# Holding back two weight blocks of the second layer until the first layer's last expert rows are stored

## What was changed

SP waits, before it issues the third block of layer 1, until both store semaphores show all 32 experts of layer 0 stored. The fourth block is issued after the third, so it waits too. Nothing else differs.

```diff
@@ -760,6 +760,9 @@
                 for at, (dst, src, wait, arrived) in enumerate(blocks[l]):
                     if wait:
                         sp.wait_ge(*wait)
+                    if l and at == 2:
+                        for j in range(2):
+                            sp.wait_ge(ys_stored[j], stored_before(l))
                     if l and at == 4:
                         for t in range(4):
                             sp.wait_ge(yg_full[t], 32 * l)
```

## The computation

```python
for l in range(DEPTH):
    mod = jax.nn.silu(c) @ w_mod[l] + b_mod[l]          # w_mod[l] is 1024 x 6144
    sh1, sc1, ga1, sh2, sc2, ga2 = jnp.split(mod[:, None, :], 6, axis=-1)
    ...
    h = rms_norm(x, norm1_g[l]) * (1 + sc1) + sh1        # the same for the context tokens
    ...
    y, yc = token_mixer(h, hc, cos, sin, w_in[l], ...)
    x = x + ga1 * y
    h2 = rms_norm(x, norm2_g[l]) * (1 + sc2) + sh2
    ...
    f = moe_ffn(tokens, w_router, router_bias, e_gate[l], e_up[l], e_down[l])
    x = x + ga2 * f[:B * S].reshape(B, S, D)
```

## Baseline

| | |
|---|---|
| time, median of 3 runs (all) | 2550.67 us (2550.67, 2557.13, 2549.64) |
| profiled execution, its time / its span | 2551.83 us / 2550.3 us |
| PE, DVE, ACT busy, share of the span | 94%, 38%, 18% |
| DMA, mean over the span | 236 GB/s |
| one block of `w_mod` in the ring | 2048 KB |
| the four layer 1 blocks of `w_mod`, issue to landing, min/median/max | 16.3 / 19.1 / 22.5 us |
| DMAs on the expert output rows in DRAM, issue to landing, min/median/max | 5.3 / 8.1 / 36.7 us |
| first / last of the eight output fetches issued | at 1445.97 / 1454.73 us |
| fifth block of layer 1 issued (all fetches landed) | at 1462.03 us |
| transposes of layer 1 begin on PE | at 1480.13 us |

### One profiled run, no edit

One profiled execution on the slowest core, in us unless ns is written; L12 is line 12 of the kernel. 1 busy time (PEld: TensorE's weight loads), 2 busy tenths in 40 slices (PEclk: granted clock), 3 DMA queues, 4 the chain that ended last, 5 costly groups with the idle time before them and its releaser, 6 DMA issues.

```text
span 2550.3 us, 35643 instructions
## 1 busy us (share of the span) xinstructions
PE 2399.9 (94%) x13956; PEld 1327.2 (52%) x13957; DVE 967.4 (38%) x2253; ACT 467.7 (18%) x975; POOL 199.1 (8%) x366
## 2 busy tenths in 40 slices
PE   6999999999998989998888799999999899999998
PEld 2445545454444457644444355567676555554553
DVE  2236546366575342211221242436458531111111
ACT  2023222222222011000000122223223111111111
POOL 3000001000000011111111100000000011010000
PEclk9999999999999989999999899999999989999999
DMA  9111117043334469999999942123466779999996
GB/s 315 67 66 66 50 65 245 17 141 104 109 107 144 165 240 388 400 407 409 404 411 420 344 128 98 66 103 92 160 185 198 264 287 415 418 421 419 419 418 271
DMA packets 124739, 602.31 MB, mean 236 GB/s; under 512 B 13425, under 2 KB 18225, under 8 KB 100881
## 3 DMA queue, kind: packets, MB, share of 16 engines
q1 hardware_dynamic: 105874, 558.14, 56.8%
q0 software_dynamic: 18752, 42.62, 5.5%
HBM read 592.87 MB, written 23.76 MB: 242 GB/s over the span
## 4 chain that ended last, share of the span: by engine, by line
PE 74%; DMA 15%; DVE 6%; issue 2%; ACT 1%; SPq 1%; POOL 0%; DVEq 0%; POOLq 0%; ACTq 0%
PE bank L1659 13%; PE bank L1513 11%; PE bank L1933 11%; DMA ring<-in_e_gate_dram 7%; PE bank L1503 7%; DMA ring<-in_e_down_dram 4%; PE bank L1672 4%; PE bank L1978 3%; PE bank L1941 3%; PE bank L1830 2%; PE score_banks L1708 2%; PE turned_banks L1718 2%; PE bank L1732 2%; PE score_banks L1978 2%; PE bank L1924 2%
## 5 line engine op out<-in xcount | busy, mean ns | idle before, releaser
L1933 PE MATMUL bank<-ring,scr 128*64 128x256 f32 x3456 | 418.6, 393 | 35.9 <-DMA ring<-in_e_gate_dram 25.8
L1933 PEld LDWEIGHTS bank<-ring,scr 128*64 128x64 f32 x3456 | 238.8, 136 | 212.9 <-DMA ring<-in_e_gate_dram 41.1
L1659 PE MATMUL bank<-HT,ring 128*128 128x512 f32 (+1 forms) x1024 | 340.9, 488 | 0.8 <-ACT scr L1182 0.4
L1513 PE MATMUL bank<-ring,HT 128*128 128x512 f32 (+1 forms) x800 | 295.4, 526 | 0.0
L1659 PEld LDWEIGHTS bank<-HT,ring 128*128 128x128 f32 x1024 | 190.9, 190 | 123.9 <-issue 111.6
L1513 PEld LDWEIGHTS bank<-ring,HT 128*128 128x128 f32 x800 | 149.4, 190 | 132.4 <-issue 126.4
L1503 PE MATMUL bank<-HT,ring 128*128 128x512 f32 (+1 forms) x512 | 196.5, 543 | 2.7 <-DMA ring<-in_w_in_dram 1.7
L1503 PEld LDWEIGHTS bank<-HT,ring 128*128 128x128 f32 x512 | 97.3, 192 | 92.8 <-issue 89.2
L1453 ACT ACTIVATE scr<-bank 128x256 f32<-128x256 f32 (+1 forms) x64 | 25.0, 390 | 648.1 <-PE bank L1933 570.7
L1182 ACT ACTIVATE ring<-bank 128x512 f32<-128x512 f32 (+1 forms) x122 | 62.2, 521 | 412.0 <-PE bank L1659 212.7
L2847 DVE COPY scr<-bank 128x256 f32<-128x256 f32 x56 | 23.8, 425 | 261.2 <-PE bank L1970 261.2
(11 more groups left out here) (327 smaller groups left out, 2625.1 us busy)
## 6 DMA issues: line engine op xcount, KB each, us to landing
ring<-in_e_down_dram SPq DMA_DIRECT2D x64, 2048.0 KB, 20.9
ring<-in_e_up_dram SPq DMA_DIRECT2D x62, 2048.0 KB, 22.7
ring<-in_e_gate_dram SPq DMA_DIRECT2D x62, 2048.0 KB, 21.8
ring<-in_w_in_dram SPq DMA_DIRECT2D x34, 2048.0 KB, 7.8
ring<-in_w_mod_dram SPq DMA_DIRECT2D x32, 1024.0 KB, 5.2
ring<-in_w_mod_dram SPq DMA_DIRECT2D x8, 2048.0 KB, 18.9
ys<-consts POOLq DMA_DIRECT2D x1, 10240.0 KB, 36.7
ring<-in_w_branch_dram SPq DMA_DIRECT2D x4, 2048.0 KB, 8.1
```

The source lines that it names most:

```text
L1513: m = pe.matmul(bank[:, 0:width], HT[:, k, t * P:t * P + P], w[:, k, 0:width], start=k == 0, stop=k == KT_D - 1)
L1659: m = pe.matmul(bank[:, 0:NQ], w[:, k, (ft % 4) * P:(ft % 4) * P + P], HT[:, k, 0:NQ], start=k == 0, stop=k == KT_D - 1)
L1933: m = pe.matmul(ps[bank][hf * HALF:hf * HALF + HALF, 0:256], XTv[:, k, :], w[:, k, :].rearrange("p (n q) -> p n q", q=4)[:, :, 2 * hf:2 * ...
```

## Measured

Change in run time: +0.38%.

The changed kernel takes 2562.8 us, median of 7 runs (2554.63 to 2565.19); the kernel before took 2550.67 us in the same comparison, median of 7 (2549.55 to 2557.13). The ratio is 1.0038, 95% interval 1.0028 to 1.0048, or 9.7 us of 2550.67 us (7.1 to 12.2). The two medians differ by more, 12.1 us, as single executions of either kernel spread over 8 to 11 us; the means of the same seven differ by 9.7 us. The changed kernel is slower. The profiled execution took 2560.34 us, its span is 2558.7 us.

The account below looks back on a forecast made before the run. Between the layers a chain of store, first-tile fetches and additions to X was taken to bound the kernel. Additions ending 12 us late, less about a microsecond for better sharing, gave 2561 us (2553.5 to 2566), slower with chance 0.74.

Parts of the forecast that it names:

- The bytes: After the last expert store, 8.4 MB of blocks and fetches move at 388 GB/s in 21.6 us; block 3 lands about 1466 us.
- The way from block 3 to X: ACT evicts block 3's partial sums before scaling the second tile: scaling at 1470 us, additions end at 1483 us, not 1471.
- The store's gain: The last expert's row store lands in 5.3 us, not 6.85 us, so it and the fetches come about 1.5 us earlier.
- Nothing later gives this back: After layer 1's additions and PE's idle matmuls, both about 12 us late, PE is the limit, so the loss stays.
- queues that share better: Blocks and fetches might share the DMA engines better, taking about a microsecond off the 12 us delay of the additions.
- The rival: Blocks outcompete fetches, block 3 is there by 1455 us, the store's 1.5 us remain: 2549 us; within 0.3% had chance 0.23.

## Looking back

### Why the prediction was right, and where its steps were off

The forecast was 2561 us (2553.5 to 2566) and slower; measured were 2562.8 us against 2550.67 us, and 2560.4 us by the ratio of 1.0038. The path to the loss was forecast rightly in the main; two of its numbers came so close because errors cancelled.

The main cause of the loss: held back until the last expert's rows are stored, the third and fourth weight block (block 2 and block 3) load one behind the other while the eight fetches of expert outputs use the same DMA engines. So PE gets block 3 at 1465.31 us instead of 1454.17 us. ACT evicts that block's partial sums ahead of scaling the second token tile, and so the additions to X of every tile but the first, and all of layer 1 behind them, start 11 us later. With both blocks still held and only ACT's order changed, the last addition started at 1469.05 us, not 1481.03 us, with block 3 as late as with the change alone. That gave back about half: the kernel was at 1.0016 of the time before (1.0006 to 1.0025), where the change alone was at 1.0038. The late block has a second way, right behind the first: PE's sixteen idle matmuls follow its last modulation row, and the transposes follow them. In the changed kernel the idle matmuls ended only 1.77 us before the transposes could start. With these also cut from sixteen to four the kernel was at 1.0006 (0.9996 to 1.0016). The same two edits in the kernel before gained nothing (1.0002, 0.9992 to 1.0011). With block 3 alone held, and ACT and PE as they were, it was at 1.0003 (0.9993 to 1.0013).

- The bytes. The prediction let 8.4 MB of blocks and fetches follow the store at 388 GB/s and put block 3 at 1466 us. They moved at about 400 GB/s from 1443.6 us, and PE took block 3 up at 1465.31 us. The mechanism held: the DMA engines stood at 111 and then 71 GB/s in the two stretches of 4 us from 1436 to 1444 us, where they had moved 388 GB/s. The hit to the microsecond is in part luck. The bytes were to move from 1443.5 us, when the store would land; it landed 1.9 us before that, but after SP issued the blocks at 1441.64 us about 2 us passed before they moved at that rate, a delay that the sum did not have. By its own terms (1443.5 and 21.6 us) the sum also makes 1465.1 us, not 1466 us.
- The way from block 3 to X. The scaling of the second tile was put at 1470 us and the end of the last addition at 1483 us; they came at 1469.50 and 1482.26 us. The mechanism, ACT's program order, is shown by the runs that change it. The Trainium skill says the same of the engine's queue in "PSUM — Partial Sum Buffer", section "Engine vs sequencer instructions": the ScalarE, VectorE and GpSimd queues are strictly first in, first out. The trace agrees: all fetched rows had landed by 1464.47 us, but the second tile's scaling started only at 1469.50 us, 0.49 us after the start of the eviction ahead of it, and DVE had idled 8.78 us for it.
- The store's gain was undersized. The step "about 1.5 us earlier" took the shortest landing seen, 5.3 us. On DMA engines left nearly idle the store was confirmed after 4.0 us, and the fetches began 2.9 us earlier, counted from the store's issue. The gain was lost all the same, as the fetches no longer set the end.
- One wait was left out. Block 2 gates the scaling of the first tile in the same way, and DVE started on that tile at 1458.19 us, later than the 1455.68 us of before. It cost nothing on top: DVE was done with the tile at 1462.0 us and then idled 8.78 us for the second one.
- "Nothing later gives this back" failed, by 1.7 us at once and, in the two profiles, by 1.1 us further on. The transposes started 11.3 us late (1491.39 against 1480.13 us), the first projection only 9.55 us late (1496.81 against 1487.26 us). Before the change PE idled 4.25 us ahead of the transposes and ran them at a granted clock of 0.50 at first, 6.14 us in all; after it PE idled 1.77 us, the clock stayed at 1.00, and they took 4.50 us. Further on PE does wait for weight blocks again, 7.9 us in all before the change (`w_out` and `e_gate` of layer 1) and 6.8 us after it, and the profiled execution's span was 8.4 us longer. So the 2561 us were close in part by luck. They lie 10.3 us above the time before, less than the 12 us by which the additions were to end late, and the only reason given was queues that share better. What was given back came from the clock at the transposes and from later waits instead. The windows of the transposes, of the kernel before and then of the changed one (bounds and length in us, busy time of PE, PE's weight loads, DVE, ACT and POOL, granted clock, DMA share, GB/s):

```profile
1480.13:1484.00 3.87, 3.87 (x18) 3.87 (x19) 3.36 (x3) 1.94 (x4) 0.00 (x0) 0.50 1.04 249
...
1491.39:1495.90 4.51, 4.37 (x32) 3.42 (x32) 3.35 (x3) 3.67 (x7) 0.00 (x0) 1.00 0.01 2
```

- The rival, in which the blocks get more than their share and block 3 is there by 1455 us, did not come: blocks and fetches ended within a microsecond of each other. The Trainium skill, "DMA: Bandwidth & Descriptors", section "Queues, rings and completion order", says that a DMA engine takes turns between the queues that have work for it. The trace agrees: beside the fetches, block 2's 2 MB took 11.0 us, about 190 of the 400 GB/s, and so did block 3's when it was held alone (11.1 us).

What stays open is how much the earlier store would be worth alone: with only block 3 held, the store took 5.95 us instead of 6.85 us, and no change of the time was measured (1.0003, 0.9993 to 1.0013). Nor was the changed kernel run with the idle matmuls cut and ACT's order left as it was.

### What to carry to other kernels

Holding a load back to clear the way for a short, urgent transfer frees bandwidth only while that transfer runs; the bytes come back afterwards, beside whatever the urgent transfer releases. Here the fetches began 2.9 us earlier and PE got the last block 11.6 us later, both counted from the store. Before moving a load, look for the instruction that consumes it and ask what stands behind that one in the same engine's program order: here a weight block that none of the additions needs delayed all but the first by way of ACT's queue. Where a load must be late, put the work that doesn't depend on it ahead of its consumer, and see whether padding work behind it (here the idle matmuls) becomes the next limit.

### What the runs showed of the hardware that was not expected

PE's clock followed the new waits. These are windows of the changed kernel (bounds and length in us, busy time with count in brackets of PE, PE's weight loads, DVE, ACT and POOL, granted clock, DMA share, GB/s): the two waits for the blocks, the work on each block behind its wait, and the start of the idle matmuls; the last row is block 2 in the run that held block 3 alone.

```profile
1446.09:1452.75 6.66, 0.00 (x1) 0.03 (x2) 0.00 (x0) 0.60 (x1) 4.68 (x5) 0.80 1.04 406
1452.75:1456.38 3.63, 3.63 (x17) 0.71 (x17) 0.00 (x0) 0.00 (x0) 0.00 (x0) 0.50 1.04 402
1458.78:1465.31 6.53, 0.00 (x1) 0.03 (x1) 3.14 (x3) 0.60 (x1) 0.00 (x0) 0.62 0.87 335
1465.31:1468.90 3.59, 3.59 (x17) 0.67 (x17) 0.00 (x0) 0.00 (x0) 0.00 (x0) 0.50 0.87 305
1473.92:1477.00 3.08, 3.08 (x5) 1.47 (x5) 3.01 (x3) 2.97 (x5) 0.00 (x0) 0.51 1.05 386
...
1449.90:1451.80 1.90, 1.90 (x18) 0.46 (x17) 0.00 (x0) 0.60 (x1) 1.59 (x2) 1.00 1.07 418
```

After both waits the granted clock was 0.50, the lower of its two levels of 1.2 and 2.4 GHz, and the eight matmuls on a block (x16 in the timeline, which counts two for each, as it counts x32 for the sixteen idle ones) took 3.64 us. In the run that held block 3 alone, block 2 came without a wait, at a granted clock of 1.00, and its eight took 1.92 us. So a late block can cost PE its wait and then some 1.7 us more. Only part of that is new with the change: in the kernel before, after waits of 1.60 and 1.73 us, the matmuls on the two blocks took 2.86 and 3.44 us, at 0.65 and 0.54. Nor does every wait bring the lower clock: in the kernel before with ACT's order changed and four idle matmuls, block 3 came after a wait of 1.39 us, and its matmuls took 1.93 us at 1.00. The idle matmuls, too, took 15.70 us in the changed kernel, as their first 3.08 us ran at 0.51; in the run with ACT's order changed they ran at 1.00 throughout and took 14.00 us.
